# Seven-product down projection, one product per level fewer in a block inverse, and a new order of weight loads in a two-layer kernel

### What is the reference?

```python
def conv_ffn(x, w_up, conv_w, conv_b, w_down):           # x: 256 x 1024, FFN_DIM = 2816
    u = x @ w_up                                         # 256 x 5632
    u_pad = jnp.pad(u, ((0, 0), (CONV_WIDTH - 1, 0), (0, 0)))
    u = sum(u_pad[:, j:j + s] * conv_w[j] for j in range(CONV_WIDTH)) + conv_b
    gate, up = jnp.split(u, 2, axis=-1)
    return (jax.nn.silu(gate) * up) @ w_down             # 2816 x 1024

x = rms_norm(x + conv_ffn(rms_norm(x, norm2), ...), final_norm)
sh1, sc1, gt1, sh2, sc2, gt2 = split(silu(c) @ w_ada + b_ada)   # the modulation, 1024 x 6144

# in the gated delta rule, for 8 heads and chunks of 64 rows:
A = jnp.where(tril_strict, jnp.einsum('bhncd,bhnsd->bhncs', kb, k) * decay, 0.0)
sol = lax.linalg.triangular_solve(eye + A, rhs, left_side=True, lower=True, unit_diagonal=True)
```

### What was edited?

The hidden blocks are now kept (22 x 256 columns), all up blocks run first, and the down projection follows by 11 pairs of blocks. A pair is multiplied by Winograd's scheme: seven products of 128 x 128 by 128 x 512 in place of eight, with four tables made from the weights by GpSimd and four sums of the hidden halves made by VectorE for each pair; seven PSUM banks hold the seven sums, and ScalarE, VectorE and GpSimd combine them into x at the end. The up weights are laid out on the host as one contiguous block of 8 KB per partition, the down weights come in three buffers of 1 MB, and the third group of modulation chunks is loaded between up blocks 4, 7, 10 and 13. The last quarter of the second group's product stands behind two up blocks. In the inverse, levels 1 to 4 no longer make the transpose by a product: XT of the next level is X turned by TensorE transposes. The short products at the start of the program are 36 and not 8. The diff, cut to its core:

```diff
 # loading queue
-                w = I["l0_ffn_w_up"].rearrange("(k p) c -> p k c", p=P)
-                for g in range(2):
-                    sp.dma_start(up_w[s][:, :, g, :], w[:, :, bass.ds(i * P + g * FF, P)]).then_inc(S[f"up{s}_loaded"], 16)
+                sp.dma_start(unit(12 + s), I["l0_ffn_w_up"][bass.ds(i, 1)].rearrange("i p c -> p (i c)")).then_inc(S[f"up{s}_loaded"], 16)
+            def load_down(p):
+                if p >= 3:
+                    sp.wait_ge(*after("down_done", p - 2))
+                sp.dma_start(down_w[p % 3], I["l0_ffn_w_down"][2 * p * P:2 * (p + 1) * P, :].rearrange("(b p) c -> p b c", p=P)).then_inc(S[f"down{p % 3}_loaded"], 16)
...
-            for n in range(10, N_FIRST):
+            for n in range(10, N_FIRST - 4):
                 load_ring(sp, n)
...
+            between = {4 + 3 * a: n for a, n in enumerate(C_ADA[2])}
+            for i in range(2, FT):
+                load_up(i, i % 2, i - 1)
+                if i in between:
+                    load_ring(sp, between[i])
+            sp.wait_ge(S["y_turned"], 4)
+            for p in range(2, NPAIR):
+                load_down(p)
 # TensorE
-            for _ in range(8):
+            for _ in range(36):
                 pe.matmul(ps[0:32, 7, 0:32], ident[:, 0:32], ident[:, 0:32], start=True, stop=True)
...
-            ada(1, 0)
+            ada(1, 0, range(3))
...
+            def ff_down(p):
+                w, t, u = down_w[p % 3], down_t[p % 2], down_s[p % 2]
+                a, b = hid[:, 2 * p, :], hid[:, 2 * p + 1, :]
+                pe.wait_ge(S["hm_ready"], 2 * p + 2)
+                pe.wait_ge(S[f"down{p % 3}_loaded"], 16 * (p // 3 + 1))
+                factors = {"p1": (a[:, 0:P], w[:, 0, 0:HALF]), "p2": (b[:, 0:P], w[:, 1, 0:HALF]), "p3": (u[:, 3, :], w[:, 1, HALF:]),
+                           "p4": (b[:, P:], t[:, 3, :]), "p5": (u[:, 0, :], t[:, 0, :]), "p6": (u[:, 1, :], t[:, 2, :]), "p7": (u[:, 2, :], t[:, 1, :])}
+                for name in PART:                        # p1 p2 p6 p7 p5 p4 p3
+                    if name == "p6":
+                        pe.wait_ge(*after("down_sums", p + 1))
+                        pe.wait_ge(*after("down_tables", 4 * p + 4))
...
+                    m = pe.matmul(ps[:, PART_BANK[name], :], left, right, start=(p == 0), stop=(p == NPAIR - 1))
...
             ff_up(0, 0, (None,))
             ff_up(1, 1, (None,))
-            ada_turn(1, 7)
-            pe.wait_ge(S["mod_ready"], 1)
-            ff_down(1, 16, 0, first=True)
+            ada(1, 0, range(3, 4))
             with pe.Fori(1, FT // 2) as i:
-                ff_up(i * 2, 0, (i * 2 - 1, i * 32 + 32))
-                ff_down(i * 2, i * 16, 1)
-                ff_up(i * 2 + 1, 1, (i * 2, i * 32 + 32))
-                ff_down(i * 2 + 1, i * 16 + 16, 0)
-            ff_down(FT, 16 * (FT // 2), 1, last=True)
-            ada(2, 6)
+                ff_up(i * 2, 0, (i * 2 - 1, i * 16 + 16))
+                ff_up(i * 2 + 1, 1, (i * 2, i * 16 + 16))
+            ada_turn(1, 7)
+            for p in range(NPAIR):
+                ff_down(p)
+            ada(2, 5)
...
             for level in range(1, 6):
...
                 for g in range(4):
                     pe.wait_ge(S["X_ready"], 4 * (level - 1) + g + 1)
                     four(g, 0, lambda o, n: pe.matmul(o, A_l[:, n, :], X[:, n, :], start=True, stop=True)).then_inc(S["T1_done"], 1)
+                if level > 1:
+                    for g in range(4):
+                        four(g, 4, lambda o, n: pe.transpose(o, X[:, n, :], ident)).then_inc(S["XT_done"], 1)
                 for g in range(4):
                     pe.wait_ge(S["N1_ready"], 4 * (level - 1) + g + 1)
+                    if level > 1:
+                        pe.wait_ge(S["XT_ready"], 4 * (level - 2) + g + 2)
                     if level < 5:
                         four(g, 4, lambda o, n: pe.matmul(o, XT[:, n, :], N1[:, n, :], start=True, stop=True)).then_inc(S["X_done"], 1)
-                    four(g, 0, lambda o, n: pe.matmul(o, N1[:, n, :], XT[:, n, :], start=True, stop=True)).then_inc(S["XT_done"], 1)
+                    else:
+                        four(g, 0, lambda o, n: pe.matmul(o, N1[:, n, :], XT[:, n, :], start=True, stop=True)).then_inc(S["XT_done"], 1)
 # VectorE, per pair: the sums of the hidden halves
+                if p >= 2:
+                    dve.wait_ge(*after("down_done", p - 1))
+                step(dve.tensor_tensor(u[:, 0, :], a[:, P:], b[:, P:], ALU.add))
+                step(dve.tensor_tensor(u[:, 1, :], u[:, 0, :], a[:, 0:P], ALU.subtract))
+                dve.tensor_tensor(u[:, 2, :], a[:, 0:P], a[:, P:], ALU.subtract)
+                dve.tensor_tensor(u[:, 3, :], b[:, 0:P], u[:, 1, :], ALU.subtract).then_inc(made("down_sums"), 1)
 # VectorE, at the end of the down projection (was one addition of 2048 columns from PSUM)
-            dve.tensor_tensor(unit(0), unit(0), bank(0, 4), ALU.add).then_inc(S["x2_ready"], 1)
+            step(dve.tensor_tensor(quarter(0, 0), quarter(0, 0), p1_sum, ALU.add))
+            step(add_part(2, quarter(0, 0), 1))
...
+            dve.tensor_tensor(u2_sum, p1_sum, bank(2), ALU.add).then_inc(made("u_sums"), 1)
...
+            dve.tensor_tensor(u3_sum, u2_sum, bank(3), ALU.add).then_inc(made("u_sums"), 1)
+            dve.wait_ge(*after("x2_part", 2))
+            step(add_part(5, quarter(1, 1), 6))
+            dve.wait_ge(*after("x2_part", 1))
+            step(add_part(5, quarter(0, 1), 6))
+            dve.wait_ge(*after("x2_part", 3))
+            add_part(6, quarter(1, 0), 7, ALU.subtract).then_inc(made("x2_ready"), 1)
+            add_part(7, quarter(0, 1), 4).then_inc(made("x2_ready"), 1)
 # GpSimd: the tables of a pair, and three additions into x
+            for p in range(NPAIR):
+                w, t = down_w[p % 3], down_t[p % 2]
+                pool.wait_ge(S[f"down{p % 3}_loaded"], 16 * (p // 3 + 1))
+                if p >= 2:
+                    pool.wait_ge(*after("down_done", p - 1))
+                pool.tensor_tensor(t[:, 0, :], w[:, 0, HALF:], w[:, 0, 0:HALF], ALU.subtract).then_inc(made("down_tables"), 1)
...
+            pool.tensor_tensor(x[:, 0, HALF:], x[:, 0, HALF:], u2_sum, ALU.add).then_inc(made("x2_part"), 1)
+            pool.wait_ge(*after("u_sums", 2))
+            for half in (1, 0):
+                c = slice(half * HALF, (half + 1) * HALF)
+                pool.tensor_tensor(x[:, 1, c], x[:, 1, c], u3_sum, ALU.add).then_inc(made("x2_part"), 1)
```

More of the change, by code:

```diff
@@ L243, in build_program @@
         up_w = [unit(12 + s).rearrange("p (k g c) -> p k g c", k=KD, g=2) for s in range(2)]
-        down_w = [unit(14, s * 1024, s * 1024 + 1024) for s in range(2)]
+        NPAIR = FT // 2
+        down_w = [unit(u).rearrange("p (b c) -> p b c", b=2) for u in (14, 15, 11)]
+        down_t = [unit(8 + s).rearrange("p (b c) -> p b c", b=4) for s in range(2)]
+        down_s = [unit(10, 1024 + HALF * s, 1024 + HALF * s + HALF).rearrange("p (b c) -> p b c", b=4) for s in range(2)]
         conv = [unit(3, s * 1024, s * 1024 + 512).rearrange("p (g t) -> p g t", g=2) for s in range(2)]
         sig = [unit(3, s * 1024 + 512, s * 1024 + 768) for s in range(2)]
-        hm = [unit(3, s * 1024 + 768, s * 1024 + 1024) for s in range(2)]
+        hid = main[:, 5 * U:5 * U + FT * T].rearrange("p (i t) -> p i t", t=T)
+        p1_sum, u2_sum, u3_sum = unit(7, 1536), unit(4, 1024, 1536), unit(4, 1536)
         fnorm = unit(4, 0, 1024)
@@ L337, in build_program @@
             ("gla_inputs", (("alow_copied", 1), ("h_sums_ready", 1), ("logs_ready", 1), ("end_diff", 1), ("q_ready", 1), ("k_ready", 2), ("vr_added", 8))),
-            ("gla_decays", (("alpha_soft", 1), ("cum_ready", 1), ("decays_ready", 2), ("end_decay", 1), ("vr_copied", 6))),
-            ("pool_tables", (("vr_tables", 8),)),
+            ("gla_decays", (("alpha_soft", 1), ("cum_ready", 1), ("decays_ready", 2), ("end_decay", 1), ("vr_copied", 6), ("p1_copied", 1))),
+            ("down_parts", (("down_done", NPAIR - 1), ("part_done", 7))),
+            ("x2_sums", (("down_sums", NPAIR), ("u_sums", 2), ("x2_ready", 2))),
+            ("pool_tables", (("vr_tables", 8), ("down_tables", 4 * NPAIR), ("x2_part", 3))),
             ("delta_sums", (("l2_sum", 2), ("l2_turned", 1), ("gcols_done", 1), ("GB_done", 1), ("pair_done", 1), ("kk_done", 2), ("kq_done", 1), ("k_turned", 1), ("v_turned", 1), ("X_turned", 1), ("w_done", 1))),
@@ L364, in build_program @@
             "gla_upd", "gla_state", "gla_inter", "y_ready", "y_turned", "yT_ready", "x1_ready")
-        sem("up0_loaded", "up1_loaded", "down0_loaded", "down1_loaded", "up_done", "down_done", "conv_tap",
-            "conv_part", "conv_ready", "gate_sig", "hm_ready", "x2_ready", "fnorm_loaded", "x3_ready", "stored")
+        sem("up0_loaded", "up1_loaded", "down0_loaded", "down1_loaded", "down2_loaded", "up_done", "conv_tap",
```

(134 more changed lines are left out.)

5 lines of the change are left out of this document (removed).

### What did one profiled run look like?

How to read it: one execution, slowest core, us unless ns; L and a number is a source line. 1 busy time by engine, 2 the same in 40 slices (tenths; PEclk the granted TensorE clock), 3 DMA queues, 4 the chain that set the end, 5 groups by cost and what they waited for, 6 DMA issues and landing times.

```text
span 1382.1 us, 21764 instructions
## 1 busy us (share of the span) xinstructions
PE 1198.0 (87%) x8844; PEld 840.1 (61%) x8845; DVE 385.9 (28%) x885; ACT 241.2 (17%) x514; POOL 87.0 (6%) x29
## 2 busy tenths in 40 slices
PE   6998899999999999999999999977776667785764
PEld 5646577777767778888779888543433333442331
DVE  2113211211221703442535321322222112222143
ACT  1312011111120210253112120211111111111112
POOL 0630000000000000001342000000000000000020
PEclk9999999999999999999999999999999879998886
DMA  8339785545535264225130039559999999699993
GB/s 321 120 135 367 278 262 160 158 136 161 162 116 187 92 212 153 92 94 182 62 122 1 1 109 403 189 222 425 425 431 427 430 427 424 285 431 427 429 428 140
DMA packets 114631, 332.66 MB, mean 241 GB/s; under 512 B 8961, under 2 KB 55169, under 8 KB 102162
## 3 DMA queue, kind: packets, MB, share of 16 engines
q1 hardware_dynamic: 114578, 331.88, 62.7%
HBM read 330.82 MB, written 1.05 MB: 240 GB/s over the span
## 4 chain that ended last, share of the span: by engine, by line
PE 71%; DMA 15%; issue 4%; DVE 3%; ACT 2%; PEld 1%; PEldq 1%; SPq 0%; DVEq 0%; ACTq 0%
PE ps L491 17%; DMA main<-in_w_up 14%; PE ps L656 11%; PE ps L1086 7%; PE ps L665 5%; PE ps L499 4%; PE ps L538 3%; PE ps L1101 2%; PE ps L991 2%; PE ps L1076 2%; PE ps L915 1%; PE ps L920 1%; PE ps L919 1%; PE ps L860 1%; PE ps L810 1%
## 5 line engine op out<-in xcount | busy, mean ns | idle before, releaser
L1086 PE MATMUL ps<-main 128*32 128x256 f32 x2176 | 160.7, 460 | 115.1 <-DMA main<-in_w_up 80.3
L491 PE MATMUL ps<-main 128*128 128x256 f32 x1088 | 240.3, 383 | 0.1
L491 PEld LDWEIGHTS ps<-main 128*128 128x128 f32 x1088 | 208.3, 192 | 32.6 <-issue 3.8
L1086 PEld LDWEIGHTS ps<-main 128*32 128x32 f32 x2176 | 85.6, 131 | 190.1 <-DMA main<-in_w_up 88.9
L656 PE MATMUL ps<-main 128*128 128x256 f32 x704 | 155.6, 379 | 4.0 <-DMA main<-in_l_ffn_w_up 2.7
L656 PEld LDWEIGHTS ps<-main 128*128 128x128 f32 x704 | 133.6, 190 | 31.2 <-issue 12.6
L1531 DVE SCALAR_TENSOR_TENSOR main<-ps,cols,main 128x255 f32<-128x255 f32 (+1 forms) x88 | 38.4, 477 | 165.2 <-ACT main L1230 162.3
L665 PE MATMUL ps<-main 128*128 128x512 f32 x176 | 79.2, 593 | 0.8 <-DVE main L1544 0.8
L1901 DVE TENSOR_TENSOR main<-main,ps 64x256 f32<-64x256 f32 x34 | 14.4, 423 | 232.0 <-ACT main L1389 232.0
L1101 PE MATMUL ps<-main 128*32 128x256 f32 x1088 | 65.8, 381 | 1.8 <-ACT main L1395 0.9
L1389 ACT ACTIVATE main<-ps 64x256 f32<-64x256 f32 x34 | 12.8, 376 | 261.1 <-PE ps L1086 261.1
(11 more groups left out here) (352 smaller groups left out, 1218.6 us busy)
## 6 DMA issues: line engine op xcount, KB each, us to landing
main<-in_w_up SPq DMA_DIRECT2D x32, 2048.0 KB, 28.1
main<-in_w_gate SPq DMA_DIRECT2D x32, 2048.0 KB, 23.7
main<-in_w_down SPq DMA_DIRECT2D x32, 2048.0 KB, 32.6
main<-in_w_in SPq DMA_DIRECT2D x15, 2048.0 KB, 7.7
main<-in_w_ada SPq DMA_DIRECT2D x12, 2048.0 KB, 13.3
main<-in_l_ffn_w_up SPq DMA_DIRECT2D x44, 512.0 KB, 5.1
main<-in_l_gla_w_in SPq DMA_DIRECT2D x6, 2048.0 KB, 13.8
main<-in_l_ffn_w_down SPq DMA_DIRECT2D x22, 512.0 KB, 3.6
```

What stands on the lines that cost most here:

```text
L491: m = pe.matmul(ps[:, banks[m4 // 2], (m4 % 2) * T:(m4 % 2) * T + T], chunk8(n)[:, k, m4 * P:(m4 + 1) * P], act[:, k, :], start=(k == 0), ...
L1086: m = pe.matmul(ps[q * SLOTS:(q + 1) * SLOTS, 5, 0:T], xsel[s][:, k, :], w, start=(k == 0), stop=(k == KD - 1))
```

### How fast was the old version?

| what | value |
|---|---|
| measured time, median of 3 (lowest to highest) | 1393.38 us (1387.62 to 1396.19) |
| the profiled execution: its own time, its span | 1383.93 us, 1382.1 us |
| TensorE products, busy in the span | 1198.0 us (87%) |
| VectorE, ScalarE, GpSimd, busy | 385.9, 241.2, 87.0 us |
| read from HBM | 330.82 MB, 240 GB/s over the span |
| mean granted TensorE clock | 0.954 |
| chain that ended last, by engine | PE 71%, DMA 15%, issue 4%, DVE 3%, ACT 2% |
| feed-forward products, L656 (up) and L665 (down) | 155.6 and 79.2 us |
| products of the inverse, L915, L919, L920 | 18.8, 16.9, 20.6 us |

### Did it help?

Faster: a run takes 1.4% less time than it did.

| what | before | changed |
|---|---|---|
| median of the timed runs (lowest to highest) | 1393.59 us (1387.62 to 1396.19) | 1370.28 us (1368.05 to 1373.39) |
| ratio, 95% interval | | 0.9855 [0.9824, 0.9886] |
| the profiled execution: its own time, its span | 1383.93, 1382.1 us | 1368.05, 1366.2 us |
| TensorE, VectorE, GpSimd, busy | 1198.0, 385.9, 87.0 us | 1185.4, 425.7, 147.3 us |
| mean granted TensorE clock | 0.954 | 0.951 |

The kernel is faster by 20.2 us (1 less 0.9855, of 1393.59 us).

The account below looks back on a forecast made before the run. TensorE was taken to set the time where the change acts; 9.4 + 3.5 - 1.9 + 2.8 + 1 + 7.2 = 22 us off 1393.4 us gave about 1372 us, range 1361 to 1383 us.

Parts of the forecast that it names:

- Inverse: In the inverse, four products of 3.57 us are exchanged for 16 transposes of 1.76 us each time: 7.2 us saved.
- Seven products: In the down projection, seven of eight products leave 66.0 us of 75.5 us: 9.4 us saved, all on the path.
- the 1 us of the forecast that was to go: Before the last down block, TensorE's wait for the last hidden block, about 1 us, was to go.
- Load waits: Around the first up blocks: 3.5 us back from the modulation load's wait, and about 2.8 us of TensorE idle for up weights.
- The deferred quarter: Products of the second modulation group's last quarter, now behind two up blocks, were to take 1.9 us off the gain.
- Tables: On GpSimd, a pair's four tables and their waits take about 4.8 us against 6.0 us of products: hidden.
- The forecast way to a slower kernel: GpSimd's instructions take twice as long, 9.5 us a pair against 6.0 us, adding 31 us: 1403 us.
- Combination: At the end of the down projection, combining the sums should take about the 2.3 us of the old addition.
- Experts: After the inverse, the experts follow by events, so what is saved ahead should move them whole.
- the longer warm-up: At the start of the program, the longer warm-up costs or gives under 1 us.

Follow-up runs that it names:

- The second timing: The changed kernel, unedited, timed again beside the kernel before on another chip: 1372.25 us (6 runs), ratio 0.9880 [0.9853, 0.9907].

### Why the prediction held, and which of its terms did not

The prediction said 1372 us with 1361 to 1383 us as its range, and 1370.28 us came: 20.2 us by the ratio (15.9 to 24.5 us by its interval) where 22 us were summed. The second timing gave 16.7 us (12.9 to 20.4 us), and the stretches of the traces add up to 18.6 us. So the mechanism held, and the sum was some 3 us too large; that the first timing came within 2 us of it is in part scatter. The main cause of the outcome is that three pieces of TensorE's own work and waiting left an unbroken path: seven products in place of eight in the down projection, transposes in place of a product in the inverse, and weight loads that no longer stand in its way. These stretches carry it, taken from the starts and lengths on the chains of waits:

| stretch of the path | before, us | changed, us | difference |
|---|---|---|---|
| start to the first value product | 52.61, 56.26, 56.34 | 55.53, 55.05 | +0.2 |
| to the first up block | 119.76, 122.23, 120.38 | 117.41, 117.02 | -3.6 |
| to the end of the down products | 232.17, 230.39, 230.59 | 222.25, 222.28 | -8.8 |
| to the next norm (the combination) | 2.35, 2.35, 2.35 | 3.01, 3.00 | +0.7 |
| to the inverse | 303.71, 303.63, 302.06 | 302.21, 302.33 | -0.9 |
| the inverse | 51.04, 51.04 | 43.74, 43.74 | -7.3 |
| to the end | 620.46, 625.30, 620.54 | 622.05, 624.28 | +1.1 |

The columns of before are the kernel before, then it with the new inverse alone (left out in the inverse's row), then it with contiguous up weights; the changed kernel has two executions. The differences of the means add to 18.6 us. Nothing was changed in the stretches to the inverse and to the end, and their -0.9 and +1.1 us are within what executions of one kind differ by; in the first stretch only the warm-up was.

Point by point:

- **Inverse, 7.2 us forecast from four products exchanged for transposes.** 7.3 us in every trace, 6.5 us (interval 3.3 to 9.7 us) in the timed runs of the kernel before with this part alone. A level went from 10.72 to 8.89 us. The reason held: TensorE was the only engine that set the levels' pace, and VectorE's copies of XT fit beneath the products even though a transpose now needs one before the next product.
- **Seven products, 9.4 us forecast.** 22 product instructions fewer of 0.43 us are 9.4 us. With eight plain products put back into the changed kernel, the stretch from the first up block to the end of the down products grew by 8.1 us and the combination fell by 0.7 us; the kernel took 1380.16 us, where the changed kernel with a shorter warm-up took 1369.31 us on the same chip. The missing 1.3 us of the 9.4 us are mostly the wait for the modulation (0.8 us): the sixth product of the first pair writes the PSUM bank that VectorE still reads, and VectorE comes to it only after the last hidden block and the second pair's sums. This wait stands in the place of the 0.8 us for which the last down block waited before, the 1 us of the forecast that was to go.
- **Load waits: 3.5 us before the first up block, 2.8 us behind the second.** The first was right: 3.6 us in the mean, and 2.4 to 5.2 us with one execution set against another. The second was too large. In the profiled execution of before, TensorE waited 2.7 us for up weights; in two further executions of kernels with the same loads ahead, 0.9 and 1.1 us. The term was taken from one trace. The deferred quarter cost its 1.9 us, and the turn of the second group, which used to stand in that wait, now costs 0.44 us in the open. So the whole stretch came to 8.8 us, where 11.3 us were forecast (9.4 + 2.8 + 1 - 1.9).
- **Why the order of loads is worth more than its waits before.** With the third group's loads back ahead of the third up block and the whole second group back ahead of the first, the changed kernel took 1379.36 us against 1372.25 us, 7.1 us more. In its trace TensorE waits 1.2 us for the modulation and 3.6 us for up weights, and the granted clock fell to 0.89 over 15 us behind each wait, which is another 3.3 us. In the kernel before a down block of 3.43 us stood between the second and the third up block and covered part of that wait. With all up blocks first that cover is gone, so the new order of blocks needs the new order of loads.
- **Tables, 4.8 us of GpSimd forecast, hidden.** They are hidden, but take 5.2 us of 6.0 us. A quarter of a 2048-column instruction is 1.13 us, and the instruction of 512 columns took 1.26 to 1.28 us with VectorE's sums not running, and 1.31 to 1.38 us beside them. So two things were left out: a part that does not shrink with the columns, and up to 0.1 us for the company of VectorE. The forecast way to a slower kernel, instructions twice as long, did not come, though only 0.8 us a pair is left.
- **Combination, 2.3 us forecast.** It took 3.0 us. Two GpSimd additions of 1.25 us run beneath the last products but for 0.2 us, and four VectorE additions of 0.65 to 0.70 us in turn follow them.
- **Experts, nothing given back.** The last stretch is 622.1 us before and 623.2 us changed in the mean, with 620.5 to 625.3 us among executions of one kind, so the microsecond between the means can't be told from scatter.

The profiled execution of before was a lucky one, and 15.9 us of span difference was too small for that reason. Up to the first value product nothing was changed in two kernels that differ from before only later, and they took 3.7 us longer there. Two things make this up. The first 16 products (L512) took 3.63 us in that execution, and 5.57 and 5.47 us in the two kernels. And the granted clock from 38 to 55 us was 1.00 in it and 0.82 to 0.92 in all seven others, where 64 products (L491) took 14.01 us in it and 15.70 us in the two kernels. The first median difference, 23.3 us, was probably too large in turn; the second timing had 17.6 us. The stretches of before add up to 1385.5 us of span, or 1387.3 us as an execution is timed, 1.8 us above its span; the timed medians of that kernel lie 3 to 6 us higher. Those of the changed kernel come to 1368.8 us, and its medians lie 1.5 to 3.5 us higher. Where the slower executions lose this, no trace shows.

### What carries over to other kernels?

Where the chain of waits runs through one engine without a gap, cut its instructions and add up their durations. Check that each helper engine's work for one round stays below the new round, scaled from a row of nearly the same size, since a quarter of a long instruction is an underestimate. When blocks are reordered, look at which waits they used to cover: up weights behind four 2 MB chunks cost 0.9 to 2.7 us with a down block ahead of them, and 3.6 us without one. A wait can also bring a stretch at the lower clock behind it, which a sum of waits leaves out. A wait or a clock dip read from one execution is a sample; take it from several before it becomes a term of the sum.

### What did the runs show of the hardware?

VectorE additions of 128x128 float32 with both inputs in SBUF took 0.28 to 0.29 us alone and 1.24 to 1.35 us while GpSimd ran its two-input instructions of 128x512, near the length of one of those (1.26 to 1.38 us). GpSimd's own slowed far less: 1.38 us in the median for the one that starts beside the sums, 1.26 us at the least. It cost nothing here, since four sums take 4.1 us of 6.0 us. By the Trainium skill, GPSIMD Engine Reference, section 1 (Specifications), GpSimd shares its SBUF interfaces with VectorE and contends with VectorE instructions that have two SBUF inputs. The trace agrees, with the numbers above; that VectorE bears nearly all of it is this case's measurement.

The speed of TensorE's products at the start differs between executions of the same code. With 8 short products ahead, the first 16 products took 3.63 us in two executions (the kernel before; the changed kernel with the short warm-up) and 5.57 and 5.47 us in two others; with 36 it was 3.63 us in all four, at the price of a start 0.6 to 1.4 us later. In the executions with 5.57 and 5.47 us the weight loads of these products started 0.43 us apart at first and about half as far apart at the end, as for the lower and the upper level of the clock (1.2 and 2.4 GHz). The profile's granted clock reads 1.00 over these products in every execution, so that this is the clock is read from the durations alone. The Trainium skill, TensorE: Matmul & The Clock Gate, section "What's actually happening", says that the number of products at the lower clock varies from run to run with the phase of the gate. The traces agree as far as these durations go. Whether the longer warm-up pays on average is open: 1369.31 us without it, 1370.28 and 1372.25 us with it, in three separate timings.
